# Four bias products of a gating head group issued together in four partition groups

### Which function is being tuned?

```python
vn = rmsnorm(v.reshape(B, T, N_HEADS_B, HEAD_DIM_B), v_norm_g.reshape(N_HEADS_B, HEAD_DIM_B))
s = jnp.einsum('hij,bcjhd->bcihd', tril(w_s), vn) + b_s[h, i]     # b_s: (4 heads, 128 positions)
b_out = u * s * silu(b_gate)
...
y = jnp.einsum('btgc,gcd->btgd', d, w_pool) * scale               # group A, the pooling mixer
a_out = y * silu(a_gate)
y = x + jnp.concatenate([a_out, b_out], axis=-1) @ w_out
```

### What does the change do?

The biases of the four heads lie at partitions 0, 32, 64 and 96, two rows each, and four bias products, one per head and bank, are issued together behind the first u product. Then come, head by head, the next head's u product and this head's chunk products. The last w_pool product, and the hook of the samples' pooling product (before, behind head 0), stand ahead of the first u product. The identity gets a load of its own into staging space, and the bias table comes replicated from the host as 128 x 258 instead of 2 x 1024.

```diff
-                hk["h0"] = [lambda: s_pool(l)]
+                hk["u0"] = [lambda: s_pool(l)]
...
             at("bg")
-            for g in range(4):
-                hh = g
+            def u_mm(hh):
                 pf, pfb = proj_fm(l, C_U + hh * 128)
-                S.emit(DVE, lambda h, pf=pf, hh=hh: h.tensor_tensor(out=mix[:, 4 + hh, :], in0=pf[:, 0:GT],
-                                                                    in1=mix[:, 4 + hh, :], op=ALU.mult),
+                S.emit(DVE, lambda h: h.tensor_tensor(out=mix[:, 4 + hh, :], in0=pf[:, 0:GT], in1=mix[:, 4 + hh, :],
+                                                      op=ALU.mult),
                        reads=[pfb, buf(f"mix{4 + hh}")], writes=[buf(f"mix{4 + hh}")])
-                if g == 0:
-                    pool_mm(3)
-                pf, pfb = bankF.alloc()
-
-                def f(h, pf=pf, hh=hh):
+
+            def bias_mm(banks):
+                def f(h):
                     r = None
-                    h.matmul(out=pf[:, 0:GT].rearrange("p (c i) -> p c i", c=TPG), lhsT=ones2[:, :],
-                             rhs=bias2[:, l, hh, :].unsqueeze(1).broadcast_to([2, TPG, 128]), start=True, stop=False)
+                    for hh in range(4):
+                        q = slice(32 * hh, 32 * hh + 2)
+                        r = h.matmul(out=banks[hh][0][:, 0:GT].rearrange("p (c i) -> p c i", c=TPG), lhsT=ones[q, :],
+                                     rhs=bias2[q, l, :].unsqueeze(1).broadcast_to([2, TPG, 128]), start=True, stop=False)
+                    return r
+                S.emit(PE, f, reads=[buf("bias2"), buf("ones")], writes=[b for _, b in banks])
+
+            def chunk_mm(hh, pf, pfb):
+                def f(h):
+                    r = None
                     for c in range(TPG):
                         r = h.matmul(out=pf[:, c * 128:(c + 1) * 128], lhsT=vn_sb[:, c, hh * 128:(hh + 1) * 128],
                                      rhs=wsT[:, l, hh, :], start=False, stop=(c == TPG - 1))
                     return r
...
+            at("u0")
+            pool_mm(3)
+            u_mm(0)
+            banks = [bankF.alloc() for _ in range(4)]
+            bias_mm(banks)
+            for hh in range(4):
+                if hh < 3:
+                    u_mm(hh + 1)
+                chunk_mm(hh, *banks[hh])
                 at(f"h{hh}")
```

More of the change, by code:

```diff
@@ L32 @@
 AW = HALO + GT
-NCPK = 128 + 16 + 8 + 64 + 2
+NCPK = 16 + 8 + 64
 C_AIN, C_AGATE, C_U, C_V, C_BGATE = 0, 512, 1024, 1536, 2048
@@ L165, in build_program @@
     vng_d = din("v_norm_g", [2, WB])
-    bs_d = din("b_s", [2, 4, 128])
+    bsr_d = din("bsr_h", [128, 258])
     wout_d = din("w_out", [2, D, D])
     fng_d = din("fng", [1, D])
+    cid_d = din("c_ident", [128, 128])
     cpk_d = din("cpk_h", [128, NCPK])
@@ L205, in build_program @@
         cpk = sb("cpk", [128, NCPK], F32)
[L206 to L210, removed]
+        gT = cpk[:, 0:16].rearrange("p (l k) -> p l k", l=2)
+        psc = cpk[:, 16:24].rearrange("p (l g o) -> p l g o", l=2, g=4)
+        invcnt = cpk[:, 24:88].rearrange("p (g t) -> p g t", g=4)
         vg_bc = sb("vg_bc", [128, 2, WB], F32)
@@ L215, in build_program @@
         epsb = sb("epsb", [128, 1], F32)
-        ones2 = sb("ones2", [2, 128], BF16)
+        ones = sb("ones", [128, 128], BF16)
+        bias2 = sb("bias2", [128, 2, 128], BF16)
         ssx = sb("ssx", [128, 96], F32)
@@ L238, in build_program @@
         sq_s = vnf[Q[3], :]
-        bias2 = smpb[0:2, :].rearrange("p (l h i) -> p l h i", l=2, h=4)
         hbs = smpb[Q[1], :]
@@ L246, in build_program @@
         mask = stg[:, 0:128]
+        identf = stg[:, 3200:3328]
         wsf = [stg[:, 128 + 512 * l:640 + 512 * l].rearrange("p (h i) -> p h i", h=4) for l in range(2)]
@@ L250, in build_program @@
         yt = hT[:, :, :].rearrange("p k t -> p (k t)").bitcast(F32).rearrange("p (a d) -> p a d", a=2)
[L251 to L254, removed]
+        bsf = g_bc[:, 0:256]
+        m01 = g_bc[:, 256:258]
+        bhif = Tt[:, 0, 0:256]
+        bhi = hb[:, 1, 0:256]
+        blo = hb[:, 2, 0:256]
         pT = [ps(f"pT{i}", [128, D], BF16) for i in range(2)]
@@ L262, in build_program @@
         ALIAS = {
-            "bhif": ["T0", "T1"], "bhi": ["hb1"], "blo": ["hb2"], "mixTs": ["hTs"], "bsf": ["g_bc2"],
+            "bhif": ["T0"], "bhi": ["hb1"], "blo": ["hb2"], "mixTs": ["hTs"], "bsf": ["g_bc2"],
             "vnf": ["vnf_q0", "vnf_q1", "vnf_q2", "vnf_q3"],
@@ L327, in stage @@
             stage_ops.append(ldma(*a, **k))
+        stage_ops.append(S.emit(ACT, lambda h: h.dma_start(out=identf, in_=cid_d[:, :]), writes=[buf("identf")], dma="cid"))
         S.emit(ACT, lambda h: h.dma_start(out=cpk[:, :], in_=cpk_d[:, :]),
-               writes=[buf(n) for n in ("identf", "gT0", "gT1", "psc0", "psc1", "invcnt", "m01")], dma="cpk")
+               writes=[buf(n) for n in ("gT0", "gT1", "psc0", "psc1", "invcnt")], dma="cpk")
         for t in range(4):
@@ L340, in build_program @@
         load_wpool(1)
-        ldma(bsf, bc(bs_d.rearrange("l h i -> (l h i)").rearrange("(o n) -> o n", o=1), 2), buf("bsf"))
+        ldma(g_bc[:, 0:258], bsr_d[:, :], buf("bsf"))
         ldma(vg_bc[:, 0, :], bc(vng_d[0:1, :]), buf("vg_bc0"), deps=[wop[f"w0_{C_V}_2"]])
@@ L356, in build_program @@
         S.emit(DVE, lambda h: h.memset(epsb[:, :], EPS), writes=[buf("epsb")])
-        S.emit(DVE, lambda h: h.tensor_copy(out=ident[:, :], in_=identf), reads=[buf("identf")], writes=[buf("ident")])
+        stage_ops.append(S.emit(DVE, lambda h: h.tensor_copy(out=ident[:, :], in_=identf), reads=[buf("identf")],
+                                writes=[buf("ident")]))
         S.emit(ACT, lambda h: h.activation(out=fix_t[:, 0:1], in_=epsb[:, :], func=AF.Sqrt), reads=[buf("epsb")],
@@ L360, in build_program @@
         S.emit(DVE, lambda h: h.memset(mix[:, 0, :], 0.0), writes=[buf("mix0")])
-        S.emit(DVE, lambda h: h.memset(ones2[:, :], 1.0), writes=[buf("ones2")])
+        S.emit(DVE, lambda h: h.memset(ones[:, :], 1.0), writes=[buf("ones")])
         S.emit(DVE, lambda h: h.memset(ss4[:, :, :], 0.0), writes=[buf("ss4")])
@@ L379, in prep_bias @@
             S.emit(DVE, lambda h: h.tensor_scalar(out=bhif, in0=bhi, scalar1=m01[:, 0:1], scalar2=None, op0=ALU.mult),
[L380 to L383, removed]
+                   reads=[buf("bhi"), bb, buf("blo")], writes=[buf("bhif")])
+            S.emit(DVE, lambda h: h.scalar_tensor_tensor(out=bias2[:, :, :].rearrange("p l i -> p (l i)"), in0=blo,
+                                                         scalar=m01[:, 1:2], in1=bhif, op0=ALU.mult, op1=ALU.add),
+                   reads=[buf("blo"), buf("bhif"), bb], writes=[buf("bias2")])
         def state_sum(l, g):
@@ L952, in f @@
                     return r
[L953 to L956, removed]
+                S.emit(PE, f, reads=[buf(f"vn{c}") for c in range(TPG)] + [buf(f"wsT{l}")], writes=[pfb])
+                S.emit(DVE, lambda h: h.tensor_tensor(out=mix[:, 4 + hh, :], in0=pf[:, 0:GT], in1=mix[:, 4 + hh, :],
+                                                      op=ALU.mult),
                        reads=[pfb, buf(f"mix{4 + hh}")], writes=[buf(f"mix{4 + hh}")])
+            at("u0")
[7 more added lines that the diff above has]
+                chunk_mm(hh, *banks[hh])
                 at(f"h{hh}")
@@ L1069, in _consts @@
             inv[g, t] = 1.0 / min(t + 1, w)
-    m01 = np.zeros((128, 2), dtype=np.float32)
-    m01[0, 0] = m01[1, 1] = 1.0
+    m01 = np.zeros((4, 32, 2), dtype=np.float32)
+    m01[:, 0, 0] = m01[:, 1, 1] = 1.0
     ident = np.eye(128, dtype=np.float32)
@@ L1082 @@
     ident, inv, m01, mask = _consts()
+    shared["c_ident"] = ident
     shared["wpool_h"] = np.ascontiguousarray(shared.pop("w_pool").transpose(0, 2, 1, 3).reshape(2, 128, 512))
     shared["cpk_h"] = np.ascontiguousarray(np.concatenate(
-        [ident, shared.pop("norm_g").reshape(2, 8, 128).transpose(2, 0, 1).reshape(128, 16),
-         shared["pool_scale"].reshape(2, 4, 128).transpose(2, 0, 1).reshape(128, 8), inv, m01], axis=1))
+        [shared.pop("norm_g").reshape(2, 8, 128).transpose(2, 0, 1).reshape(128, 16),
+         shared["pool_scale"].reshape(2, 4, 128).transpose(2, 0, 1).reshape(128, 8), inv], axis=1))
+    bsr = np.zeros((4, 32, 258), dtype=np.float32)
+    bsr[:, 0:2, 0:256] = shared["b_s"].transpose(1, 0, 2).reshape(4, 1, 256)
+    bsr[:, :, 256:258] = m01
+    shared["bsr_h"] = bsr.reshape(128, 258)
     w_s = shared.pop("w_s")
     shared["wsk_h"] = np.ascontiguousarray(np.concatenate([mask, w_s.transpose(3, 0, 1, 2).reshape(128, 1024)], axis=1))
-    shared["wb_h"] = np.ascontiguousarray(np.concatenate([w_s[:, :, 0, 0].reshape(1, 8), shared["b_s"][:, :, 0].reshape(1, 8)],
+    shared["wb_h"] = np.ascontiguousarray(np.concatenate([w_s[:, :, 0, 0].reshape(1, 8), shared.pop("b_s")[:, :, 0].reshape(1, 8)],
                                                          axis=1))
```

### What does the profiler show before the change?

How to read it: one execution, slowest core, us unless ns; L and a number is a source line. 1 busy time by engine, 2 the same in 40 slices (tenths; PEclk the granted TensorE clock), 3 DMA queues, 4 the chain that set the end, 5 groups by cost and what they waited for, 6 DMA issues and landing times.

```text
span 503.9 us, 7706 instructions; the slowest of 8 cores (498.2 to 503.9 us)
## 1 busy us (share of the span) xinstructions
PE 467.4 (93%) x2382; PEld 214.3 (43%) x2428; DVE 339.4 (67%) x665; ACT 176.1 (35%) x294; POOL 102.8 (20%) x140
## 2 busy tenths in 40 slices
PE   2868998999999899999999999999999999999991
PEld 1423444444444345444444444444454444444440
DVE  3977528759766666876787757565764767886565
ACT  3224152480026402239133640023701380333044
POOL 8360012410051100251016100024000500161000
PEclk9999999999999899999999999999999999999996
DMA  7999999990059300550037000000000000220013
GB/s 191 150 166 152 210 189 200 167 120 2 0 86 147 60 1 1 169 169 1 2 95 240 3 5 1 0 1 27 4 1 0 1 1 1 85 105 2 1 42 125
DMA packets 22375, 36.85 MB, mean 73 GB/s; under 512 B 1664, under 2 KB 16384, under 8 KB 22304
## 3 DMA queue, kind: packets, MB, share of 16 engines
q0 software_dynamic: 14912, 14.94, 21.9%
q1 hardware_dynamic: 6704, 20.26, 13.7%
q10 hardware_dynamic: 720, 1.16, 0.7%
HBM read 42.06 MB, written 10.09 MB: 104 GB/s over the span
## 4 chain that ended last, share of the span: by engine, by line
PE 74%; DMA 7%; DVE 6%; issue 5%; ACT 3%; POOL 3%; ACTq 0%; DVEq 0%; POOLq 0%
PE pF L505 49%; PE pF L966 17%; DMA win<-w_in 7%; PE pT L489 2%; PE pF L950 2%; PE pF L947 2%; PE pF L719 1%; PE pF L918 1%; ACT vscr L757 1%; POOL win L305 1%; DVE Tt L546 1%; DVE xg L972 1%; DVE mix L938 1%; ACT vscr L464 1%; ACT hT L792 1%
## 5 line engine op out<-in xcount | busy, mean ns | idle before, releaser
L505 PE MATMUL pF<-hT,win 128*128 128x512 bf16 x1001 | 231.5, 382 | 7.6 <-DVE vn_sb L588 2.8
L505 PEld LDWEIGHTS pF<-hT,win 128*128 128x128 bf16 x1024 | 98.8, 98 | 123.5 <-issue 12.6
L966 PE MATMUL pF<-wout,mix 128*128 128x512 bf16 x497 | 112.8, 379 | 3.1 <-DVE wout L388 0.9
L966 PEld LDWEIGHTS pF<-wout,mix 128*128 128x128 bf16 x512 | 48.9, 98 | 58.5 <-issue 4.2
L578 POOL TENSOR_TENSOR ss<-ss,nhalf 128x4 f32<-128x4 f32 (+1 forms) x34 | 37.2, 1093 | 152.9 <-DVE ss L576 152.8
L505 PE MATMUL pF<-win,hT 128*128 128x512 bf16 x266 | 60.3, 379 | 1.6 <-DVE hT L493 1.3
L972 DVE TENSOR_TENSOR xg<-pF,xg 128x512 f32<-128x512 f32 x64 | 43.9, 688 | 21.2 <-PE pF L966 19.8
L464 ACT ACTIVATE vscr<-xg 128x1024 bf16<-128x1024 f32 x40 | 42.3, 1056 | 44.2 <-DVE xg L972 38.5
L479 ACT ACTIVATE hb<-xg,ssx 128x1024 bf16<-128x1024 f32 x28 | 32.0, 1144 | 66.8 <-PE pT L489 56.1
L473 POOL TENSOR_TENSOR ssx<-ssx,nhalf 128x1 f32<-128x1 f32 (+1 forms) x22 | 15.0, 682 | 187.1 <-DVE ssx L471 169.1
L569 ACT ACTIVATE vscr<-pF 128x512 f32<-128x512 f32 x32 | 19.1, 597 | 96.4 <-PE pF L505 65.5
(11 more groups left out here) (98 smaller groups left out, 340.4 us busy)
## 6 DMA issues: line engine op xcount, KB each, us to landing
xg<-x SPq DMA_DIRECT2D x16, 512.0 KB, 6.5
win<-w_in POOLq DMA_DIRECT2D x8, 1024.0 KB, 74.8
y<-xg SPq DMA_DIRECT2D x12, 512.0 KB, 3.2
wout<-w_out POOLq DMA_DIRECT2D x4, 1024.0 KB, 35.9
win<-w_in POOLq DMA_DIRECT2D x4, 256.0 KB, 14.1
win<-w_in POOLq DMA_DIRECT2D x2, 512.0 KB, 22.0
y<-hT SPq DMA_DIRECT2D x4, 256.0 KB, 2.5
y<-hT ACTq DMA_DIRECT2D x4, 256.0 KB, 2.7
```

The costliest lines, as they stand in the source:

```text
L505: r = h.matmul(out=out_ap, lhsT=lhsT(k), rhs=rhs(k), start=(k == 0), stop=(k == 7))
L966: r = h.matmul(out=pf[:, :], lhsT=mix[:, k, i * 128:(i + 1) * 128], rhs=wout[l][:, k, hf * 512:(hf + 1) * 512], start=(k == 0), stop=(k == 7))
```

### How fast was the old version?

| what | value |
|---|---|
| time, median of 3 runs | 504.48 us (504.33 to 505.32) |
| the profiled execution's own time | 505.44 us |
| its span on the slowest core | 503.9 us |
| TensorE matmul busy | 467.4 us, 93% |
| VectorE busy | 339.4 us, 67% |
| ScalarE busy | 176.1 us, 35% |
| bias products (L947), 32 | 12.3 us busy, 385 ns mean |
| chunk products (L950), 128 | 12.7 us busy, 222 ns mean |
| TensorE's share of the chain that ended last | 74% |

### What happened to the run time?

Change in run time: +0.33%.

The changed kernel takes 506.5 us (median of 20 runs) against 504.69 us for the kernel before: 1.0033 times as long, 95% interval 1.0022 to 1.0045. So it is 1.7 us slower by the ratio (1.8 us by the medians), where 4.2 us less was forecast. Its profiled execution took 507.02 us, with a span of 505.5 us on the slowest core.

What follows compares the result with a forecast made beforehand. TensorE was taken to set the pace where the change acts. From 504.5 us, minus 8.4 (concurrent bias products), plus 3.2 (stalls) and 0.4 (last item), came 499.7 us; the point was 500.3 us, between 497.3 and 503.9 us.

Steps and rivals of the forecast that it cites:

- the samples' pooling product: In items 2 and 4, directly behind the samples' u step, it makes TensorE stand about 1.6 us, twice: 3.2 us.
- the concurrent case: Four bias products run at the same time in their row groups: 1.2 us gained per item, three times likelier than in turn.
- the forecast's way to a slower kernel: Bias products run in turn, paying 0.1 us between groups; nothing saved, two stalls stand alone: 507.7 us; slower 0.08.
- One reading behind the price: U stage: eight u products before a bias product take 1.82 us, against 1.73 us with no height change behind them.
- the first item: It waits on weights, so the gain was counted over only seven of the eight items.
- the full gain in item 1: Item 1 counted among the seven items gaining 1.2 us each if concurrent, 8.4 us over all seven.
- the new order: The new bank order after the change, priced at nothing.
- the end: The last item gives about 0.4 us back, waiting for VectorE.

### Why was the prediction wrong: the gain came, and two waits ate it?

**Main cause.** The change made the kernel 1.7 us slower by the ratio of 1.0033 (506.5 us for 504.69 us by the medians) because its gain of 1.25 us per item was lost again in three of eight items to waits of TensorE for VectorE and to the lower clock behind them. With the samples' pooling product put one u product later, the changed kernel took 502.22 us; with VectorE's mask product and longest state sum of item 1 moved ahead of the b_gate products, 504.03 us; with both, 498.97 us, ratio 0.9863 to the kernel before.

**Right: the bias products run together.** The prediction took the concurrent case as three times likelier and priced it at 1.2 us per item. Four bias products in four row groups took 0.33 us in the chain, one alone had taken 0.32 us, and the u stages of items 3, 5 and 6 (from the first bias product to the first output product) went from about 8.6 to 7.3 us. The Trainium skill, "TensorE: Matmul & The Clock Gate", Part 3, says that products in different row groups run concurrently; this trace agrees, with four in the time of one. So the forecast's way to a slower kernel, products in turn and two stalls alone (507.7 us), lies near the measured time but is not what happened. One reading behind the price was off without harm: the eight products to which the chain gives 1.73 us do have a bias product behind them; the chain books the step with the bias product (0.32 us for 0.22 us of columns).

**Right: no clear gain in the first item.** It was left out of the sum because that item waits on weights. It came out 0.6 us longer in the profiled execution, and between 0.8 us shorter and 0.4 us longer in the four other runs of the changed kernel with something moved or added, all with the same loads.

**Mis-sized: the samples' pooling product.** The prediction saw that this product would now wait for VectorE's copy of dsT, twice (items 2 and 4), and charged 1.6 us each. The wait was 1.94 us. What was missing is what stands behind it: on seven of eight cores in item 4 the next u product ran mostly at 1.2 GHz (granted clock 0.56) and took about 3.2 us for 1.73 us. With TensorE kept busy in place of the wait by eight useless products, that u product ran at full speed, and item 4 up to its bias products fell from 43.24 to 41.76 us: of the 3.7 us that this stretch had lost, about 1.4 us was the lower clock. The trace of the kernel before had a row from which to price it: behind a wait of 2.4 us for VectorE in item 2, eight products took 3.29 us instead of 1.89 us at a granted clock of 0.57, and five of its eight cores showed it. Items 2 and 4 were priced at +0.8 us together, gain included; they measured +4.5 us. The same move alone in the kernel before cost 5.4 us.

**Wrong: counting the full gain in item 1, and the new order at nothing.** The prediction took every item after the first as set by TensorE around the u products. In item 1 VectorE sets the end of that stage: it carries a mask product and four state sums between the heads and had no idle time from 115 us on. TensorE had already waited 0.86 us there before the change, and that stood among its waits, but the prediction took the neighbouring stretches, which had no such wait, for the whole kernel. TensorE arrived 1.0 us sooner, VectorE finished 0.5 us later because it got head 0's chunk result behind the second u product, and the wait became 2.37 us, with the twelve products behind it at a granted clock of 0.61 (4.36 us for 2.75 us) on six of eight cores. Forecast for item 1: -1.2 us; measured: +1.3 us. Moving 2.5 us of VectorE work to an earlier, idler place brought the wait back to 0.84 us and 2.5 us of time. The new order, priced at nothing, also brought a wait of 0.39 us for a copy by VectorE in items 2 and 4 each.

**About right: the end.** In the last item the wait for VectorE at the output products grew from 0.3 to 0.9 us, so 0.6 us was given back where 0.4 us was forecast.

Added up by the stages of the traces, the forecast for items 1 to 7 was -4.8 us and they measured +1.9 us. Of the 6.7 us between, 3.7 us are the two items with samples: 0.7 us for the longer waits, 1.4 us for the clock in item 4, about 0.6 us for the clock in item 2 (slow on eight cores instead of five), 0.8 us for the two new waits of 0.39 us. 2.5 us are item 1. The rest is 0.5 us in the four other items, mostly because the output stage of items 3, 5 and 6 is 0.16 us longer, whose cause is open.

What stays open is when the clock falls: no run shows why one wait of 1.94 us cost it and another of the same length did not.

### What carries over to other kernels?

A saving on TensorE counts only where TensorE is what the stage waits for, item by item: look at every item for waits at the end of the stage, not at one clean item, and put VectorE's side work where VectorE idles. When a small product is moved ahead of a large one, ask what the large one was hiding; put the product whose operand another engine must still prepare behind work that needs nothing. Price a stall of about 2 us on a busy TensorE at up to nearly twice its length, since the clock may fall behind it (waits of 1.94 us and 2.37 us each cost up to about 1.6 us more). The device time is that of the slowest core, so a loss that strikes only some cores counts in full: a wait of 2.4 us for VectorE in item 2, which the change did not touch, still cost the slowest core the clock when the others were out.

### What did the hardware show that was not expected?

Waits of 1.94 us and 2.37 us after a long busy stretch were enough for the granted clock to fall to the lower level for most of the next 3 to 4 us (0.56 and 0.61 over the products behind them), while waits of 0.84 to 0.86 us left it at full. It isn't a fixed price: the 1.94 us wait cost the clock in item 4 on seven of eight cores in the changed kernel, and in the kernel before with only the pooling product moved, on none. A wait of 2.4 us in item 2 cost it on five of eight cores in the kernel before. And one thing that the forecast had worked out was borne out: a two-row bias product costs about 0.1 us going in (0.33 us for 0.22 us of columns) and 0.1 us coming out (the eight products behind it took 1.83 us for 1.73 us). That is about half of what packing four of them saved: six such steps per item, 0.6 us, beside three column times, 0.65 us.
